# Spreading GpSimd's three first weight sums over three low halves in the down projection

## The edit

`weight_sums` on GpSimd is taken apart into three functions, and each is called behind another low half. Before, the three sums for unit r + 1 follow the low half of piece 5 of unit r in one run. Now the first follows the low half of piece 1 of unit r + 1, the second that of piece 3 of unit r, and the third that of piece 4 of unit r. The fourth sum stays behind the low half of piece 2. The arithmetic is the same.

```diff
-        def weight_sums(r):
-
+        def first_weight_sum(r):
             A, W = raw(r), sums(r)
             for h in "ab":
                 pool.wait_ge(*since(f"raw{r % 2}{h}", 16 * (r // 2 + 1)))
             pool.wait_ge(S["wlo_p"], U.done(r - 1, 5))
             pool.wait_ge(*since("wsum", 4 * r))
             pool.tensor_tensor(W[:, 0], A[:, 2], A[:, 3], ALU.add).then_inc(S["wsum"], 1)
+
+        def second_weight_sum(r):
+            A, W = raw(r), sums(r)
             pool.wait_ge(*since("wsum", 4 * r + 1))
             pool.tensor_tensor(W[:, 1], W[:, 0], A[:, 0], ALU.subtract).then_inc(S["wsum"], 1)
+
+        def third_weight_sum(r):
+            A = raw(r)
+            pool.wait_ge(*since("wsum", 4 * r + 2))
             pool.tensor_tensor(A[:, 2], A[:, 0], A[:, 2], ALU.subtract).then_inc(S["wsum"], 1)
...
                     if product == 2 and of >= NPAIR:
                         last_weight_sum(of)
-                    elif product == 5 and NPAIR - 1 <= of < NU - 1:
-                        weight_sums(of + 1)
+                    elif product == 1 and of >= NPAIR:
+                        first_weight_sum(of)
+                    elif product == 3 and NPAIR - 1 <= of < NU - 1:
+                        second_weight_sum(of + 1)
+                    elif product == 4 and NPAIR - 1 <= of < NU - 1:
+                        third_weight_sum(of + 1)
```

## The computation

```python
    x = x + (jax.nn.sigmoid(ga) * a_out + jax.nn.sigmoid(gb) * b_out) @ w_o
    x = x + jnp.square(jax.nn.relu(_rms_norm(x, g_mlp) @ w_up)) @ w_down
    x = x + jax.nn.sigmoid(_rms_norm(x, g_ple) @ w_ple_gate) * (pe @ w_ple_in)
```

## Where the time went without the edit

| what | value |
|---|---|
| median of three runs | 2024.91 us |
| profiled execution, time / span | 2024.31 us / 2022.5 us |
| TensorE busy over the span | 1997.1 us (99%) |
| GpSimd busy over the span | 787.5 us (39%) |
| in the 41 us from 1635 us: PE / POOL / DVE / ACT busy | 39.39 / 39.24 / 30.77 / 18.03 us |
| in the 41 us from 1799 us: PE / POOL / DVE / ACT busy | 41.00 / 36.69 / 28.99 / 18.47 us |
| start of three residual adds in a row, one for each strip | 1719.92, 1721.40, 1722.87 us |
| mean granted TensorE clock | 0.998 |

### One profiled run, no edit

The page is one execution under the profiler, slowest core; times in us unless marked ns, Lnnn a source line. Parts: engine busy times, 40 slices in busy tenths (PEclk is TensorE's granted clock), DMA queues, the critical chain, the costliest instruction groups (busy, mean ns, idle before and its releaser), DMA issues.

```text
span 2022.5 us, 35438 instructions
## 1 busy us (share of the span) xinstructions
PE 1997.1 (99%) x14076; PEld 1953.2 (97%) x14076; DVE 1193.4 (59%) x1791; ACT 893.4 (44%) x1609; POOL 787.5 (39%) x623
## 2 busy tenths in 40 slices
PE   8999999999999999999999999999999899999999
PEld 6999999999999999999999999999999899999999
DVE  7444665665674524777711535776767667776655
ACT  7444444545442234666612135443434644444531
POOL 0211111111111122222212135555555999999841
PEclk9999999999999999999999999999999999999999
DMA  8225344344355421111111233434344654444132
GB/s 284 61 86 187 134 151 161 101 162 151 101 178 186 103 64 48 49 47 41 48 43 42 71 131 107 138 134 160 134 159 175 221 170 155 149 146 150 53 149 86
DMA packets 99817, 248.52 MB, mean 123 GB/s; under 512 B 22827, under 2 KB 35479, under 8 KB 97571
## 3 DMA queue, kind: packets, MB, share of 16 engines
q1 hardware_dynamic: 99652, 246.25, 36.3%
HBM read 193.70 MB, written 54.87 MB: 123 GB/s over the span
## 4 chain that ended last, share of the span: by engine, by line
PE 86%; POOL 9%; DVE 2%; DMA 1%; issue 1%; ACT 1%; SPq 0%; POOLq 0%; ACTq 0%; DVEq 0%
PE ps L1846 29%; PE ps L1246 24%; PE ps L1913 23%; POOL dn_lo L2309 4%; PE ps L1285 2%; PE ps L1326 2%; DMA dn_raw<-w_ds 1%; POOL dn_raw L2321 1%; PE ps L1317 1%; PE ps L1301 1%; POOL dn_raw L2327 1%; POOL dn_sum L2320 1%; PE ps L1940 1%; POOL dn_sum L2318 1%; PE ps L1858 1%
## 5 line engine op out<-in xcount | busy, mean ns | idle before, releaser
L1246 PE MATMUL ps<-act_lo,w_hi 128*128 128x352 f32 x1056 | 351.0, 332 | 0.2
L1246 PE MATMUL ps<-act_hi,w_lo 128*128 128x352 f32 x1056 | 339.7, 322 | 0.0
L1246 PE MATMUL ps<-act_hi,w_hi 128*128 128x352 f32 x1056 | 339.0, 321 | 0.0
L807 POOL TENSOR_TENSOR w_lo<-w_raw,w_hi 128x1024 fp32r<-128x1024 f32 (+1 forms) x44 | 104.9, 2384 | 561.0 <-ACT w_hi L833 561.0
L2291 POOL TENSOR_TENSOR w_lo<-w_raw,w_hi 128x1024 fp32r<-128x1024 f32 (+1 forms) x54 | 129.9, 2405 | 426.7 <-ACT w_hi L1978 426.7
L1246 PEld LDWEIGHTS ps<-act_lo,w_hi 128*128 128x128 f32 x1056 | 198.4, 188 | 2.6 <-DVE act_lo L389 0.9
L1246 PEld LDWEIGHTS ps<-act_hi,w_hi 128*128 128x128 f32 x1056 | 199.2, 189 | 0.1
L1246 PEld LDWEIGHTS ps<-act_hi,w_lo 128*128 128x128 f32 x1056 | 198.2, 188 | 0.0
L1913 PE MATMUL ps<-op_lo,dn_hi 128*128 128x264 f32 x896 | 184.9, 288 | 7.9 <-POOL dn_lo L2309 4.7
L2463 DVE TENSOR_TENSOR x_res<-x_res,ps 128x528 f32<-128x528 f32 x208 | 141.6, 699 | 74.9 <-PE ps L1913 73.7
L1913 PE MATMUL ps<-op_lo,up_hi 128*128 128x264 f32 x896 | 183.0, 285 | 2.4 <-DVE hid_stage L2450 2.2
(11 more groups left out here) (324 smaller groups left out, 4364.8 us busy)
## 6 DMA issues: line engine op xcount, KB each, us to landing
hid_raw<-hid_dram SPq DMA_DIRECT2D x56, 528.0 KB, 4.0
w_raw<-w_qkv SPq DMA_DIRECT2D x36, 512.0 KB, 5.0
hid_dram<-hid_stage SPq DMA_DIRECT2D x16, 1056.0 KB, 5.0
probs_bc<-probs_dram SPq DMA_DIRECT2D x8, 2048.0 KB, 8.2
up_raw<-w_us SPq DMA_DIRECT2D x32, 512.0 KB, 6.5
dn_raw<-w_ds SPq DMA_DIRECT2D x64, 256.0 KB, 3.7
hid_dram<-hid_stage SPq DMA_DIRECT2D x16, 792.0 KB, 3.5
kcache<-kc SPq DMA_DIRECT2D x16, 512.0 KB, 5.4
```

Of the source, the lines that this page charges most:

```text
L807: pool.tensor_tensor(w_lo[:, b % 2, 0:nk], w_raw[:, b % 2, 0:nk], w_hi[:, b % 2, 0:nk].bitcast(F32), ALU.subtract).then_inc(S["wlo"], 1)
L1246: ins = pe.matmul(pj[c][:, 0:CH], w[:, b % 2, k], x[:, k, c * CH:(c + 1) * CH], start=k == 0 and x is act_lo, stop=k == KD - 1 and w is w_lo)
```

## Forecast, written ahead of the run

The prediction took TensorE, waiting for VectorE's residual adds, to bound the down stage. Its first-order sum was 0 us, with contention of -2 to +3 us, giving 2025.0 us, range 2021.5 to 2028.5 us.

## On the chip

Change in run time: +0.20%.

With the change the kernel takes 2028.85 us (median of 15 runs, 2028.06 to 2029.70) against 2024.91 us before (15 runs, 2022.62 to 2026.92). The ratio is 1.0020, 95% interval 1.0013 to 1.0027: about 3.9 us slower. The profiled execution took 2029.55 us, with a span of 2027.8 us and a mean granted TensorE clock of 0.999.

What follows compares the result with a forecast made beforehand.

Steps and rivals of the forecast that it cites:

- What bounds the stage: Down stage: TensorE sets the pace and waits for VectorE's residual adds; GpSimd's low halves have some five strips in hand.
- its example: Down stage: the strip waiting until 1709.29 us was said to follow the last of VectorE's three residual adds, ending at 1709.28.
- No direct effect on the path: Down stage: low halves up to 2.2 us sooner or one sum later, none on the path; first-order sum 0 us.
- The size and sign of the contention: GpSimd sums beside VectorE's op_lo: shifts of up to 0.6 us, in both directions, -2 to +3 us in all.
- those places: Places beside VectorE's op_lo where sums move on or off; GpSimd was said to be as busy there as before.
- A second term: VectorE's residual adds in the down stage were said to have only about 0.4 us in hand.
- The way to slower that was named: Third sum delays low half and fourth sum onto both op_lo; adds 0.3 us late in 31 units, about 2034 us.
- The chances: Whole kernel: faster by over 0.2% 0.08, within 0.2% 0.79, slower 0.13.
- an upper bound for a gain: TensorE's idle time before down-stage strips, 4.7 us in 7 waits: nearly all a better GpSimd order could return, 0.23%.

## Afterwards

### Why the prediction was wrong

The prediction was 2025.0 us with a range of 2021.5 to 2028.5 us; the kernel took 2028.85 us, 3.9 us more than before and just above the range. In what follows op_lo is VectorE's instruction that makes the low halves of the hidden rows, most units have a first and a second one, and a low half without this name is GpSimd's, of a weight piece.

**What bounds the stage: right.** The prediction held that TensorE waits for VectorE's residual adds and not for GpSimd's low halves, though the trace names dn_lo, because the low half it needs is several pieces old. The run in which GpSimd was made to wait for the end of each second op_lo (26.8 us in all) shows it: the time fell from 2028.85 to 2021.24 us. The traces show it too: in the changed kernel's trace, at each of the 17 waits of 0.2 us and more that follow the long wait near 1655 us, the low half that TensorE reads had ended at least 8 us before, and a residual add 0.07 us before. The prediction misread one detail of its example: what had just ended was the second of three adds, at 1709.19 us; the third ran from 1709.28 to 1709.98, and TensorE went on at 1709.26.

**No direct effect on the path: right, with one slip.** The prediction put the cost of later or earlier low halves and sums at nothing. The low half of piece 1 now starts at 1721.91 instead of 1723.50 us, that of piece 2 at 1727.21 instead of 1726.62 us, and TensorE waits for neither. It also held that the second and third sums are ready before ScalarE wants them. At the stage's entry they were not: up to 1632 us the trace puts four waits of ScalarE's high halves down to the third sum, 4.7 us in all, and two to the second, 0.75 us. This cost nothing that shows, as TensorE went on from its long wait near 1655 us at 1655.00 us, 1655.29 before.

**The size and sign of the contention: the step that failed.** The prediction said that GpSimd is as busy as before at those places, "so I expect shifts in both directions, -2 to +3 us in all". The busy share was the wrong thing to look at. What decides is which engine's operation is open when the other wants to start, and the change makes that the same in nearly every unit. The second sum starts 0.24 us before the first op_lo (1.63 us in place of 1.26); that holds GpSimd's next low half back, and two operations later the low half of piece 2 starts 0.04 us before the second op_lo, which takes 1.82 us. Before, the phases drifted: of 28 first or single op_lo 18 took over 1.45 us and of 21 second ones 11; with the change 28 and 20. So the shifts did not go in both directions: the 49 op_lo took 82.6 us instead of 75.0. A second term was mis-sized: the adds were said to have about 0.4 us in hand, and behind the second op_lo they have 0.15 us, as a second op_lo of 1.46 us already makes TensorE wait 0.05 us and one of 1.82 us 0.42 us.

**The main cause** of the 3.9 us is therefore VectorE's second op_lo of a unit, stretched by a GpSimd operation that started just ahead of it: from 1.27 to 1.82 us in the unit around 1727 us, and from a mean of 1.49 to one of 1.76 us over all 21. Its adds come 0.42 us late, and TensorE waits 0.41 to 0.44 us, 14 times from 1655 us to the end of the down stage. With that one collision taken away, and the rest of the change kept, the kernel took 2021.24 us, less than before the change, when 11 of the 21 were stretched too. The first collision sets up the second: with the first two sums put back and only the third moved, which frees most first op_lo, the time was 2022.95 us.

**The way to slower that was named: right in kind, wrong in part.** It had the adds 0.3 us late in 31 units, for about 2034 us. They are 0.42 us late in 14 places, since one unit in four has only one op_lo and others had waits already. It blamed the third sum. Moving the third sum one place later or earlier left the collision (2028.63 and 2031.69 us); moving it alone made the kernel faster. The second sum, put right ahead of the first op_lo, was not looked at, though its place could have been estimated from the trace before: the high half of piece 3 ended at 1723.19, a low half is 0.70 us from start to start, so the sum would start near 1723.9, 0.3 us ahead of the op_lo at 1724.20.

**The chances.** They leaned on an upper bound for a gain (4.7 us of waits) and had no bound for a loss. Even with the prediction's own 0.4 us in hand, a possible stretch of 0.6 us on each of two op_lo was in the trace of the kernel before, and should have moved weight to slower. That the time came within 0.4 us of the range is luck: the step that gave the range did not see the repeating collision.

### What to carry to other kernels

Where two engines stretch each other, don't ask how busy the other engine is, but which of its operations will be open when the critical one starts, and whether the new order makes that the same each time round. An operation that fills a gap on a slack engine may be the one that holds up the engine with little slack. Here the first two sums were cheap where they stood before, beside residual adds that read PSUM (2022.95 us), and dear beside op_lo (2028.85 us). When a wait is named after an engine whose result for this step was ready long ago, compare the ends of all that the step waits for, and hold that engine back on purpose: if the time doesn't rise, it was another.

### What the runs showed of the hardware

**The order of starting decides who is stretched, and by how much.** The lead of the GpSimd operation over the start of op_lo and what op_lo then took:

| kernel | GpSimd started ahead by | op_lo took |
|---|---|---|
| before, second op_lo | 0.59 us | 1.27 us |
| only the third sum moved, second op_lo | 0.40 us | 1.46 us |
| changed, first op_lo | 0.24 us | 1.63 us |
| changed, third sum one place later, second op_lo | 0.05 us | 1.80 us |
| changed, second op_lo | 0.04 us | 1.82 us |

All fit, within 0.01 us, 1.26 us plus what was left of 0.60 us from GpSimd's start, though GpSimd's operation is recorded as 0.74 us. So do, within 0.03 us, all but two of the 294 op_lo from 1590 to 1945 us in the six traces. The two are in the kernel before (at 1724.20 and 1817.74 us): a low half is recorded as starting 0.00 and 0.03 us behind op_lo, and yet op_lo took 1.85 and 1.87 us, so in so close a race the recorded starts don't tell who came first. Elsewhere, where op_lo came first, GpSimd's operation waited for its end (the fourth sum, 1.63 us from 1728.03, ends 0.59 us behind the op_lo that ended at 1729.07). VectorE's residual adds, with one input in PSUM and the other in SBUF, kept their mean of 699 ns in both kernels. The Trainium skill, SBUF — State Buffer, section "Who interferes with whom", states that a VectorE instruction with two SBUF inputs contends with a GpSimd instruction that reads SBUF, that one with at most one SBUF input, outside the 2-port modes, does not, and that issue order decides who blocks. The trace agrees in all three: 1.26 to 1.82 us for op_lo, 699 ns for the adds, and the rows of the table. Of VectorE's 2-port modes the same section says that whoever issues first has the shared pair for the whole instruction. Here, with two SBUF inputs, VectorE's op_lo was held up as if for 0.60 us from the start of a GpSimd instruction that is recorded as lasting 0.74 us, and the measurement decides.

**TensorE's clock at the entry of the stage.** In slices of 10 us, the clock is the third number from the end (then DMA share and GB/s). The kernel before, and then the one in which GpSimd was held back:

```profile
1580.00:1590.00 10.00, 7.33 (x52) 7.15 (x52) 10.00 (x10) 6.10 (x11) 9.84 (x8) 0.85 0.32 102
1590.00:1600.00 10.00, 10.00 (x70) 10.00 (x70) 6.89 (x7) 5.51 (x11) 9.69 (x11) 0.81 0.99 341
```

```profile
1580.00:1590.00 10.00, 6.85 (x56) 6.58 (x54) 10.00 (x10) 5.74 (x11) 9.92 (x8) 1.00 0.47 151
1590.00:1600.00 10.00, 8.04 (x67) 7.96 (x66) 6.28 (x7) 5.95 (x12) 10.00 (x11) 1.00 0.96 330
```

After a wait of 2.7 us at the entry the first shows a mean of 0.81 to 0.85, which is part of each slice at the lower of the two levels (1.2 and 2.4 GHz). The second had waits of 3.1 us and 2.0 us there and shows none of it. With the change the same slices had 0.86 and 0.97. Why the clock falls in one execution and not in another is left open, and so is whether this is part of why the kernel before scatters by 4.3 us over its 15 runs. It does not touch the waits and stretches compared above from 1655 us on, where the granted clock was 1.00.
